# A two-block transformer on one core: the second half's convolution inputs as plain fp32 products

## What was changed

The 32 halves of pass 2 that make `c_h`, `c_c`, `c_b` and `c_z` (8 column blocks of each) are used as they were loaded, in fp32, with the normalised tokens in fp32 too (a new copy XF, laid over the buffer HW): eight plain fp32 matmuls per product instead of 24 in fp32r. No high and low parts are made of these halves. A RAW buffer of theirs comes free when TensorE has used it, and each such product gives the expert steps a credit of 1.25 instead of 1.

```diff
+WHOLE = range(HALVES, HALVES + 32)
...
+        XF = at("XF", [128, 8, 256], F32, top[0] - 8192)
...
+            def product_whole(done, out, key, x, lo, hi):
+
+                j = half[0]
+                i = bank(out, *key)
+                pe.wait_ge(*dma(f"raw_in{j % NRAW}").at(j))
+                w = RAW[:, j % NRAW, :].rearrange("p (k n) -> p k n", k=8)
+                for k in range(8):
+                    t = mm(PS[:, i, 0:hi - lo], w[:, k, :], x[:, k, lo:hi], start=k == 0, stop=k == 7)
+                t.then_inc(*done.by(*key))
+                raw_used[j] = freed_by[j] = (done, key)
+                half[0] += 1
+                experts(beats.more(1.25))
...
             def conv(p):
                 g, l, lo, W, xo = shape_of(p)
                 normed_ready("L", p)
+                if p == DEPTH:
+                    for b in range(2):
+                        pe.wait_ge(*sig("xf_done").at(b, 1))
                 for j in range(8):
-                    product_T(sig("mm_conv_h"), sig("hs_done"), (p, j), XH, XL, 0, W)
-                    product_T(sig("mm_conv_c"), sig("u_done"), (p, j), XH, XL, 0, W)
-                    product_T(sig("mm_conv_b"), sig("yb_done"), (p, j), XH, XL, lo, W)
-                    product_T(sig("mm_conv_z"), sig("zs_done"), (p, j), XH, XL, lo, W)
+                    for done, out, c0_ in ((sig("mm_conv_h"), sig("hs_done"), 0), (sig("mm_conv_c"), sig("u_done"), 0),
+                                           (sig("mm_conv_b"), sig("yb_done"), lo), (sig("mm_conv_z"), sig("zs_done"), lo)):
+                        if p == DEPTH:
+                            product_whole(done, out, (p, j), XF, c0_, W)
+                        else:
+                            product_T(done, out, (p, j), XH, XL, c0_, W)
...
                     j = high[0]
+                    if j in WHOLE:
+                        high[0] += 1
+                        continue
...
                         act.wait_ge(*sig("x_turned").at(kind, n, k, h))
+                        if kind == "L" and n == DEPTH:
+                            act.wait_ge(*sig("xt_done").at(kind, n, 1))
+                            do(XF[:, sl, col:col + rows], v[:, :, 0:rows], ACT.Copy).then_inc(*sig("xf_done").by(k, h))
...
-                    if j - HALVES in KEPT:
+                    if j - HALVES in KEPT or j in WHOLE:
                         continue
...
                     j = loaded[0]
-                    if j >= NRAW:
+                    if j - NRAW in WHOLE:
+                        if half[0] <= j - NRAW:
+                            break
+                        done, key = raw_used[j - NRAW]
+                        sp.wait_ge(*done.at(*key))
+                    elif j >= NRAW:
```

More of the change, by code:

```diff
@@ L175 @@
     "act_merge": "gb_done yh_done y_squared ym_squared y_root",
-    "act_norm": "x_squared x_root xh_done",
+    "act_norm": "x_squared x_root xh_done xf_done",
     "act_second": "q_done glt_done gz_done gate_exp gate_log fg_done f_done k_done v2_done gt_done",
@@ L495, in two_blocks @@
         banks, beats = Banks(4), Beats()
-        freed_by = {}
+        freed_by, raw_used = {}, {}
         def f32(x):
@@ L1381, in splits @@
                     low[0] += 1
-                    if j - HALVES in KEPT:
+                    if j - HALVES in KEPT or j in WHOLE:
                         continue
-                    if j - NSPLIT in KEPT:
-                        dve.wait_ge(*dma(f"low_kept{j % NSPLIT}").at(j - NSPLIT))
+                    kept = max((i for i in KEPT if i < j and i % NSPLIT == j % NSPLIT), default=None)
+                    if kept is not None:
+                        dve.wait_ge(*dma(f"low_kept{j % NSPLIT}").at(kept))
                     dve.wait_ge(*sig("hi_done").at(j))
```

## The program it belongs to

```python
def first_block(x, meta, pre_norm_g, w_in, b_in, ...):
    h = jnp.concatenate([meta_b, x], axis=1)              # 16 + 512 tokens of 1024
    for l in range(2):
        xn = _rmsnorm(h, pre_norm_g[l])
        proj = xn @ w_in[l] + b_in[l]
        c_h, c_b, c_c, c_z, r_q, r_k, r_v, r_z, g_a, g_b = jnp.split(proj, split_at, axis=-1)
        y_a = _short_conv_branch(c_h, c_b, c_c, c_z, conv_w[l], conv_b[l], w_conv_out[l])
        y_b = _retention_branch(r_q, r_k, r_v, r_z, ret_gn_g[l], w_ret_out[l])
        y = jax.nn.sigmoid(g_a) * y_a + jax.nn.sigmoid(g_b) * y_b
        h = h + _rmsnorm(y @ w_o[l], post_norm_g[l])
    return h[:, 16:]

def _short_conv_branch(h, gb, gc, z, conv_w, conv_b, w_out):
    u = gc * h                                             # then a causal convolution of width 3
    y = gb * (conv_b + conv_of(u)) * jax.nn.silu(z)
    return y @ w_out

def peer_ffn(xn, w_q, sub_keys, u, v):                     # second block, per 128 tokens
    # top 16 of 128 + 128 keys per head -> 128 experts per token, softmax weights g
    act = gelu(einsum('td,thkd->thk', xn, u[expert]))
    return einsum('thk,thkd->td', g * act, v[expert])
```

## Where the time went without the edit

| quantity | value |
|---|---|
| time, median of 3 runs | 3460.02 us (3456.37 to 3462.86) |
| the profiled execution's own time / its span | 3461.34 us / 3460.0 us |
| PE (TensorE) busy | 2596.3 us, 75% |
| DVE (VectorE) busy | 2132.5 us, 62% |
| ACT (ScalarE) busy | 1089.7 us, 31% |
| POOL (GpSimd) busy | 1180.7 us, 34% |
| HBM read / written | 906.02 MB / 22.15 MB |
| chain that ended last | PE 53%, DVE 18%, POOL 14%, issue 7%, DMA 4%, ACT 4% |

### Its profile

One profiled execution on the slowest core, in us unless ns is written; L12 is line 12 of the kernel. 1 busy time (PEld: TensorE's weight loads), 2 busy tenths in 40 slices (PEclk: granted clock), 3 DMA queues, 4 the chain that ended last, 5 costly groups with the idle time before them and its releaser, 6 DMA issues.

```text
span 3460.0 us, 46954 instructions
## 1 busy us (share of the span) xinstructions
PE 2596.3 (75%) x19064; PEld 2186.7 (63%) x19064; DVE 2132.5 (62%) x3904; ACT 1089.7 (31%) x1575; POOL 1180.7 (34%) x1040
## 2 busy tenths in 40 slices
PE   7999989999889867999879999887986100333354
PEld 6999789989878767988779877676674000000010
DVE  5555556545547699998878767663546788444300
ACT  4434445444452333444344434343132000000000
POOL 0000000000000002466435555432604677777575
PEclk9999999999999988999889999998987555555577
DMA  5554345554543546899879999886957889999898
GB/s 170 181 162 156 127 160 157 186 162 148 169 143 119 183 149 225 335 352 332 298 266 402 406 402 372 325 325 234 406 197 259 318 270 381 373 410 409 336 409 352
DMA packets 262518, 931.28 MB, mean 269 GB/s; under 512 B 31968, under 2 KB 33664, under 8 KB 261792
## 3 DMA queue, kind: packets, MB, share of 16 engines
q0 software_dynamic: 149184, 543.23, 40.9%
q1 hardware_dynamic: 113120, 385.07, 32.7%
HBM read 906.02 MB, written 22.15 MB: 268 GB/s over the span
## 4 chain that ended last, share of the span: by engine, by line
PE 53%; DVE 18%; POOL 14%; issue 7%; DMA 4%; ACT 4%; SPq 0%; DVEq 0%; ACTq 0%; POOLq 0%
PE PS L584 11%; PE PS L586 11%; PE PS L585 11%; POOL US L2050 4%; POOL RAW L2039 4%; DVE WL L1387 3%; PE PS L604 3%; PE PS L741 3%; PE PS L605 3%; PE PS L606 3%; PE PS L639 3%; POOL US L2039 3%; DMA US<-in_peer_v,IDXT 2%; POOL VC L2050 2%; DVE US L1422 2%
## 5 line engine op out<-in xcount | busy, mean ns | idle before, releaser
L2039 POOL DMA_INDIRECT US<-in_peer_u,IDX x360 | 484.8, 1347 | 1766.2 <-DVE GW L1530 1312.0
L584 PE MATMUL PS<-XH,WH 128*128 128x256 f32 (+1 forms) x3136 | 908.6, 290 | 63.8 <-DVE WL L1387 41.8
L585 PE MATMUL PS<-XL,WH 128*128 128x256 f32 (+1 forms) x3136 | 898.5, 287 | 0.0
L586 PE MATMUL PS<-XH,WL 128*128 128x256 f32 (+1 forms) x3136 | 898.5, 287 | 0.0
L1387 DVE TENSOR_TENSOR WL<-RAW,WH 128x1024 fp32r<-128x1024 f32 x604 | 726.3, 1218 | 128.4 <-ACT WH L971 127.0
L971 ACT ACTIVATE WH<-RAW 128x1024 fp32r<-128x1024 f32 x616 | 641.0, 1051 | 425.9 <-PE PS L606 216.7
L584 PEld LDWEIGHTS PS<-XH,WH 128*128 128x128 f32 x3136 | 602.5, 192 | 105.7 <-issue 54.1
L586 PEld LDWEIGHTS PS<-XH,WL 128*128 128x128 f32 x3136 | 603.1, 192 | 0.0
L585 PEld LDWEIGHTS PS<-XL,WH 128*128 128x128 f32 x3136 | 601.8, 192 | 0.0
L2050 POOL DMA_INDIRECT US<-in_peer_v,IDXT x368 | 382.0, 1038 | 293.2 <-PE PS L639 120.0
L639 PE MATMUL PS<-US,BED 128*32 128x512 f32 x1472 | 227.8, 748 | 202.3 <-DMA US<-in_peer_v,IDXT 202.2
(11 more groups left out here) (287 smaller groups left out, 4206.4 us busy)
## 6 DMA issues: line engine op xcount, KB each, us to landing
RAW<-in_halves SPq DMA_DIRECT2D x616, 512.0 KB, 4.5
low<-WL SPq DMA_DIRECT2D x12, 512.0 KB, 6.1
WL<-low POOLq DMA_DIRECT2D x12, 512.0 KB, 4.8
US<-in_peer_v,IDXT POOLq DMA_INDIRECT x368, 8.8
US<-in_peer_u,IDX POOLq DMA_INDIRECT x360, 8.1
rows<-HW SPq DMA_DIRECT2D x10, 512.0 KB, 3.8
HW<-in_x SPq DMA_DIRECT2D x8, 512.0 KB, 5.5
DT<-in_decay SPq DMA_DIRECT2D x16, 256.0 KB, 4.9
```

The source lines that it names most:

```text
L584: mm(PS[:, i, 0:hi - lo], wh[:, k, cols], xh[:, k, lo:hi], start=k == 0, stop=False)
L585: mm(PS[:, i, 0:hi - lo], wh[:, k, cols], xl[:, k, lo:hi], start=False, stop=False)
L586: t = mm(PS[:, i, 0:hi - lo], wl[:, k, cols], xh[:, k, lo:hi], start=False, stop=k == nk - 1)
L2039: go(out=row_at(m), out_offset=None, in_=d["peer_u_2"], in_offset=bass.IndirectOffsetOnAxis(ap=IDX[:, gb % 2, n:n + 1], axis=0)).then_inc( ...
```

## On the chip

Run time went down by 0.68%.

The changed kernel takes 3433.93 us (median of 4 runs, 3430.67 to 3445.98) against 3459.81 us before: 25.9 us less, a ratio of 0.9932 with a 95% interval of 0.9906 to 0.9958.

A forecast was written before the change was run, and what follows sets the result against it. VectorE was taken to bound the 32 products: 147 - 39 + 11 = 119 us, 122 with friction, a gain of 25; about 3 us for a longer start left 22 to 23, giving 3437 us, between 3415 and 3456.

The forecast's parts named there:

- The main cause: Pass 2's 32 products: VectorE sets the pace; dropping 32 low parts of 1.22 us takes 39 us from it.
- The sum for the stage: The 32 products: VectorE 119 us and TensorE 111 us nearly level, with friction 122 us instead of 147, gaining 25.
- Plain fp32 was priced: TensorE in the 32 products: 3.5 us per product of eight plain matmuls, raising its floor from 90 to 111 us.
- The VectorE term: VectorE during the 32 products: 147 - 39 + 11 = 119 us needed.
- The credit of 1.25: Expert steps during the 32 products: eight units pulled forward, about nine row products of 1.21 us, 11 us.
- The copies to XF: Start of the stage: four more ScalarE copies of 0.81 us and the wait for both normalised tiles add about 3 us.
- What reaches the end: Whole kernel: 22 to 23 us of the stage's gain were expected to reach the end.
- later stages keep their work: Stages after the 32 products: work unchanged, experts nine rows ahead, so 22 to 23 us reach the end.
- The way to the other side: DMA full at 1420 us: weight loads come late for TensorE, gain lost, about 3475 us; chance of slower 0.08.

## Review

### Why the prediction was right

**The main cause: 32 subtractions on VectorE that are no longer made.** The 32 products are those of the convolution's inputs in pass 2. The prediction read from VectorE's 37 busy us in 40, beside TensorE's 26 to 32 at a granted clock of 0.87, that they waited for VectorE, which makes one low part (1.22 us) for each. That is right, and shown from both sides. With the high and low parts made again in the changed kernel, and used by no product, the 32 went from 124.5 us back to 156.9 us and the kernel to 3471.39 us, above the 3459 us of before. With the low parts alone left out of the kernel before, and all 24 matmuls and ScalarE's high parts kept, the 32 went from 146.9 to 117.0 us and the kernel to 3421.22 us. The plain fp32 products won nothing by themselves: with the same credit of 1 the 32 took 118.4 us in plain fp32 and 117.0 us in fp32r without low parts.

**The sum for the stage: 122 us expected, 124.5 measured (147 before).** It was made of 119 us of VectorE and 111 us of TensorE, nearly level, plus friction. Plain fp32 was priced from the score matmuls at 3.5 us for a product; it measured 3.56 us with a credit of 1, where TensorE waited for nothing among the products (113.8 us for 32), and 3.65 us in the changed kernel, 116.7 us, with 7.4 us of waits for VectorE on top. Against that stand the 2.8 us of 24 fp32r matmuls at full clock. The VectorE term was too large: it took the whole 147 us of before for VectorE's work, and VectorE was busy for 134 of them, and for 110 us of the stage in the changed kernel. So TensorE, and not VectorE, was the busier of the two there, and the sum came within 2.5 us in part because the one term was 9 us too high while the other, with its waits, was too low. That part is luck; that VectorE set the pace before, and that the two engines come close after, is not. The page "FP8 and Floating Point Precision" of the Trainium skill, section "TensorE Precision Notes", says that true fp32 takes four passes through the array. This trace agrees: 256 columns took 0.44 us in the fully busy stretch at granted clock 0.98, which is 4.1 cycles a column at 2.4 GHz, against 0.117 us, 1.1 cycles, in fp32r (341 matmuls in 40 us).

**The credit of 1.25: nine more row products expected, eight measured (18 against 10).** With them TensorE waits 7.4 us for VectorE; with a credit of 1 it waits for nobody among the products, and they took 118.4 us.

**The copies to XF: 3 us expected, 1.4 measured.** The term took 0.81 us for each of four copies; they took 0.62 us, and run partly beside the transposes and VectorE's own share.

**What reaches the end: 22 to 23 us expected, 25.9 us by the medians, with an interval of about 14.5 to 32.5 us (0.42% to 0.94% of 3459.81).** The step "later stages keep their work" held for their work but not for their time. With credit 1.25 the heads of pass 2 took about 3 us longer and those of pass 3 about 7 us longer than with credit 1, in three traces against three, and in pass 3 VectorE waited 28 to 33 us for gathered rows instead of 8 to 10. Part of it comes back before the products end: in the two traces of the changed kernel 16.4 and 20.7 us of the gain are left at the last product, against 31.2 us with a credit of 1. The part after it lasted about as long as before (833.7 and 829.9 us against 832.7), so the rows pulled forward won nothing there. That the medians show 25.9 us, above both of these traces, is within the scatter of single executions, 15 us among four; the runs settle the stage and not the last 5 us of the total, and that the median came within 3 us of the forecast is in part luck.

**The way to the other side, weight loads late on a full DMA, about 3475 us, did not come.** The DMA share was 1.03 at 1420 us in both kernels, and in the heads of pass 2 ScalarE waited 12.0 us for weight loads, against 9.4 us before. In pass 3 gathered rows did come late, but as far as the traces show they were issued later, and not slowed by the DMA (10.9 us from issue to landing in one of them, against 10.4 us before). That took a part of the gain, not all.

### What to carry to other kernels

A longer product can be the faster one: where another engine prepares operands for TensorE and is the one that is full, count that engine's work per product first and take the more expensive matmul if it needs no preparation. Before giving the freed engine other work in the same stage, look at how near the next bound is; here, with a credit of 1, TensorE's 114 us already filled the 118 us of the stage and VectorE was busy for 101 of them, and the extra credit cost 6 us on the spot. And when a schedule hands out work by counts, pulling some of it forward moves everything behind it, so the later stages have to be timed too.

### What the runs showed that was not expected

Preparing the operands and throwing them away cost at least as much as using them (156.9 us for the 32 products against 146.9): TensorE's wait only changed its name, from the low part (28.7 us) to VectorE's outputs in the banks (22.2 us). A wait's releaser names the last event; behind it, both times, stood a VectorE that was busy 91 to 92% of the stage. The granted clock of TensorE followed: 0.87 to 0.88 before, where it stood waiting for a quarter of the time, 0.96 to 1.00 in the changed kernel. So part of what the waits cost was the lower clock beside them: the same 512 plain fp32 instructions were busy for 113.8 us at a mean clock of 0.97, where nothing was waited for, and for 126.8 us at 0.89 with the parts made and thrown away.

The stretch after the last product, where the experts run alone, lasted 832.7 us before, 833.7 us and 829.9 us in the two traces of the changed kernel, 833.1 us with the parts made again, 833.0 us without low parts and 832.2 us with a credit of 1: whatever is won earlier arrives there nearly unchanged.
